# RWKV inverse, levels 1 to 5: two chunks of a head share a 128x128 product, and the inverse is kept in halves

## The edit

At level l the diagonal blocks have the width w = 2^l. From level 1 to 5 the inverse is stored in two halves of 128x256: the even blocks of columns of all four problems, and the odd ones. `ld` multiplies the odd rows of the strict part, for the two chunks of a head side by side (`LTS`, copied by ScalarE), by all four 64-column pieces of the even half, two products of 128x128 in place of four; the terms between the two chunks are masked out. Only the odd half is turned, by two transposes. `dx` is two products. VectorE adds the result to the even half and writes it into the layout of the next level, ScalarE copies the odd half there. Level 1 is now done like the others, with a turned half from TensorE in place of one made by VectorE in `gram`. The masks for the new layout are built once, ahead of the first unit, by 35 small products and two copies. Level 6 stays as it was.

```diff
...
 
-RW_ACT = ["turned"] + [f"dt{l}" for l in range(2, LEVELS + 1)] + ["rhs0", "sa0", "y0", "rhs1", "sa1", "y1"]
+RW_ACT = ["turned", "low"] + [f"dt{l}" for l in range(1, LEVELS + 1)] + ["rhs0", "sa0", "y0", "rhs1", "sa1", "y1"]
 RW_DVE = ["ar", "inv0"] + [f"{s}{l}" for l in range(1, LEVELS + 1) for s in ("x", "d")] + ["gf", "state"]
...
     CU, EP = sb("CU", [P, 2, 129], 152), sb("EP", [P, 2, 129], 153.0625)
-    LT, DI, DT = sb("LT", [P, 4, P], 154.25), sb("DI", [P, 4, P], 156.25), sb("DT", [P, 4, P], 158.25)
+    LT, DT = sb("LT", [P, 4, P], 154.25), sb("DT", [P, 4, P], 158.25)
+    DIS = [sb("DI0", [P, 4 * P], 137)[:, :], sb("DI1", [P, 4 * P], 156.25)[:, :]]
+    LTS = [sb("LTA", [P, 2 * P], 135)[:, :], sb("LTB", [P, 2 * P], 136)[:, :]]
     XI, ET = sb("XI", [P, 4, P], 160.25), sb("ET", [P, 4, P], 162.25)
     GTR, FTR = sb("GTR", [P, 4, P], 154.25), sb("FTR", [P, 4, P], 156.25)
...
         def wide(w, s):
 
             return w[:, s, :, :].rearrange("p k n -> p (k n)").rearrange("p (k n) -> p k n", k=4)
+
+        def block_half(a, t):
+
+            return a[:, t * 256:(t + 1) * 256]
+
+        def grown(a, l):
+
+            w = 2 ** l
+            if l + 1 < LEVELS:
+                return a.rearrange("p (s g t o) -> p g s t o", s=2, t=2, o=w)
+            return a.rearrange("p (g s t o) -> p g s t o", s=2, t=2, o=w)
+
+        def by_next(a, l):
+
+            return a.rearrange("p (g s o) -> p g s o", s=2, o=2 ** l)
+
+        def lower_of(l, q):
+
+            return LT[:, q, :] if l == LEVELS else LTS[l % 2][:, q * P:(q + 1) * P]
+
+        def turned_bank(l):
+
+            return M[1][:, :] if l == LEVELS else M[1][:, 0:256]
 
         def dup_views(dst, s):
 
...
                     decays(0)
+                elif what == "masks":
+                    act.wait_ge(mask_pe, 1)
+                    act.activation(cb("level", 4 * P, 1), M[0][:, :], ACT.Copy)
+                    act.activation(cb("level", i=5), M[1][:, 0:P], ACT.Copy).then_inc(mask_done, 1)
 
...
                     act.activation(EM[:, i, :], CU[:, i, 1:129], ACT.Exp, scale=KAPPA, bias=NKMID[:, i:i + 1])
                 act.activation(IMID, NKMID, ACT.Exp).then_inc(prep_act, 1)
+
+            def low_half(l):
+
+                w = 2 ** l
+                src = LT[:, :, :].rearrange("p a (b t o) -> p t (a b) o", t=2, o=w)[:, 1, :, :]
+                return act.activation(LTS[l % 2].rearrange("p (g o) -> p g o", o=w), src, ACT.Copy)
 
             def rwkv(u, stage):
...
                                    M[3][:, 256:260], ACT.Copy).then_inc(rw_act, 1)
-                elif stage.startswith("ld") and stage != "ld1":
-                    act.wait_ge(rw_flip, u * (LEVELS - 1) + int(stage[2:]) - 1)
-                    act.activation(DT[:, :, :], M[1][:, :].rearrange("p (a n) -> p a n", a=4), ACT.Copy)\
+                elif stage == "gram":
+                    act.wait_ge(rw_low, u + 1)
+                    low_half(1).then_inc(rw_act, 1)
+                elif stage.startswith("ld"):
+                    l = int(stage[2:])
+                    if l < LEVELS:
+                        act.wait_ge(rw_dve, step(RW_DVE, f"d{l - 1}" if l > 1 else "inv0", u))
+                        act.activation(grown(DIS[(l + 1) % 2], l)[:, :, :, 1, :], by_next(block_half(DIS[l % 2], 1), l), ACT.Copy)
+                        if l + 1 < LEVELS:
+                            low_half(l + 1)
+                    act.wait_ge(rw_flip, u * LEVELS + l)
+                    probs = 4 if l == LEVELS else 2
+                    act.activation(DT[:, 0:probs, :], turned_bank(l).rearrange("p (a n) -> p a n", a=probs), ACT.Copy)\
                        .then_inc(rw_act, 1)
...
                     le = [M[h][:, :].rearrange("p (c w n) -> p c w n", c=2, w=2) for h in range(2)]
                     for h in range(2):
-                        mark(dve.tensor_tensor(LT[:, 2 * h:2 * h + 2, :], le[h][:, :, 0, :],
-                                               cb("su").unsqueeze(1).broadcast_to((P, 2, P)), ALU.mult))
+                        ins = dve.tensor_tensor(LT[:, 2 * h:2 * h + 2, :], le[h][:, :, 0, :],
+                                                cb("su").unsqueeze(1).broadcast_to((P, 2, P)), ALU.mult)
+                    ins.then_inc(rw_low, 1)
                     for h in range(2):
                         mark(dve.tensor_tensor(XI[:, 2 * h:2 * h + 2, :],
                                                M[2 + h][:, 0:256].rearrange("p (c n) -> p c n", c=2),
                                                cb("level").unsqueeze(1).broadcast_to((P, 2, P)), ALU.mult))
                     settle()
                     idb = IDENT.unsqueeze(1).broadcast_to((P, 4, P))
-
-                    done(dve.tensor_tensor(DI[:, :, :], XI[:, :, :], idb, ALU.add))
-                    mark(dve.tensor_tensor(DT[:, :, :], LT[:, :, :],
-                                           cb("level0t").unsqueeze(1).broadcast_to((P, 4, P)), ALU.mult))
-                    for h in range(2):
-                        mark(dve.tensor_tensor(ET[:, 2 * h:2 * h + 2, :], le[h][:, :, 1, :],
-                                               cb("iu").unsqueeze(1).broadcast_to((P, 2, P)), ALU.mult))
-                    settle()
-                    mark(dve.tensor_tensor(DT[:, :, :], DT[:, :, :], idb, ALU.add))
+                    quads = lambda a: a.rearrange("p a (b t o) -> p t a b o", t=2, o=2)
+
+                    for t in range(2):
+                        ins = dve.tensor_tensor(block_half(DIS[1], t).rearrange("p (a b o) -> p a b o", a=4, o=2),
+                                                quads(XI[:, :, :])[:, t, :, :, :], quads(idb)[:, t, :, :, :], ALU.add)
+                    done(ins)
+                    for h in (1, 0):
+                        ins = dve.tensor_tensor(ET[:, 2 * h:2 * h + 2, :], le[h][:, :, 1, :],
+                                                cb("iu").unsqueeze(1).broadcast_to((P, 2, P)), ALU.mult)
+                        if h == 1:
+                            ins.then_inc(rw_et, 1)
+                    mark(ins)
                 elif stage.startswith("ld"):
                     pe()
-                    done(dve.tensor_tensor(XI[:, :, :], M[2][:, :].rearrange("p (a n) -> p a n", a=4),
-                                           cb("level", i=int(stage[2:])).unsqueeze(1).broadcast_to((P, 4, P)),
-                                           ALU.mult))
+                    l = int(stage[2:])
+                    k = 4 if l == LEVELS else 2
+                    if u == 0 and l == 1:
+                        dve.wait_ge(mask_done, 1)
+                    done(dve.tensor_tensor(XI[:, 0:k, :], M[2][:, 0:k * P].rearrange("p (a n) -> p a n", a=k),
+                                           cb("level", i=l).unsqueeze(1).broadcast_to((P, k, P)), ALU.mult))
                 elif stage.startswith("dx"):
                     pe()
 
-                    last = stage == f"dx{LEVELS}"
-                    if not last:
-                        done(dve.tensor_tensor(DI[:, :, :].rearrange("p a n -> p (a n)"), M[0][:, :],
-                                               DI[:, :, :].rearrange("p a n -> p (a n)"), ALU.add))
+                    l = int(stage[2:])
+                    if l < LEVELS:
+                        done(dve.tensor_tensor(grown(DIS[(l + 1) % 2], l)[:, :, :, 0, :], by_next(M[0][:, 0:256], l),
+                                               by_next(block_half(DIS[l % 2], 0), l), ALU.add))
                     else:
                         done(dve.tensor_tensor(DT[:, :, :].rearrange("p a n -> p (a n)"), M[1][:, :],
                                                DT[:, :, :].rearrange("p a n -> p (a n)"), ALU.add))
...
 
             def setup(what):
-                if what == "lora":
+                if what == "masks":
+                    pe.wait_ge(gates, 2)
+                    pe.wait_ge(late_in, 16)
+                    for l in range(1, LEVELS):
+                        o = M[(l - 1) // 4][:, (l - 1) % 4 * P:(l - 1) % 4 * P + P]
+                        mm(o, IDB, IDB, start=True)
+                        for j in range(l):
+                            mm(o, IDB, cb("level", i=j))
+                            ins = mm(o, cb("level", i=j), IDB, stop=j == l - 1)
+                    ins.then_inc(mask_pe, 1)
+                elif what == "lora":
                     pe.wait_ge(kn_sqrt, 3)
                     pe.wait_ge(evac[0], EV[V_BLOCK])
...
                 elif stage.startswith("ld"):
                     l = int(stage[2:])
                     after_dve("inv0" if l == 1 else f"d{l - 1}")
-                    for p in range(4):
-                        ins = mm(M[2][:, p * P:(p + 1) * P], LT[:, p, :], DI[:, p, :], start=True, stop=True)
-                    if l > 1:
-                        ins.then_inc(rw_pe, 1)
-                        for p in range(4):
-                            ins = pe.transpose(M[1][:, p * P:(p + 1) * P], DI[:, p, :], IDENT)
```

(24 more changed lines are left out.)

## The computation

```python
def step(state, inp):
    r_t, w_t, k_t, v_t, a_t, b_t = inp
    sa = jnp.einsum('bhvk,bhk->bhv', state, a_t)
    state = (state * w_t[:, :, None, :] + sa[..., None] * b_t[:, :, None, :]
             + v_t[..., None] * k_t[:, :, None, :])
    return state, jnp.einsum('bhvk,bhk->bhv', state, r_t)

p_a, p_b, p_c, p_d = _split(h @ w_in[l], (A_COLS, B_COLS, C_COLS, D_COLS))
y_a = _rwkv7_mix(p_a, ...)
y_b, y_c, y_d = ...                       # sparse attention, band attention, retention
mix = jnp.concatenate([y_a, y_b, y_c, y_d], axis=-1) @ w_out[l]
...                                       # norm, gated MLP with w_up and w_down, norm
```

## The kernel as it stood

| what | value |
|---|---|
| time, median of 3 runs | 1390.85 us |
| span of the profiled execution | 1387.6 us |
| TensorE busy over the span | 1310.5 us (94%) |
| VectorE busy over the span | 983.9 us (71%) |
| ScalarE busy over the span | 564.8 us (41%) |
| from 284 to 341 us, about one unit: TensorE, VectorE, ScalarE busy | 55.04, 46.49, 21.61 of 57 us |
| from 284 to 341 us: granted TensorE clock, transfer rate | 1.00, 202 GB/s |

### One profiled run, no edit

How to read it: one execution, slowest core, us unless ns; L and a number is a source line. 1 busy time by engine, 2 the same in 40 slices (tenths; PEclk the granted TensorE clock), 3 DMA queues, 4 the chain that set the end, 5 groups by cost and what they waited for, 6 DMA issues and landing times.

```text
span 1387.6 us, 20251 instructions
## 1 busy us (share of the span) xinstructions
PE 1310.5 (94%) x7449; PEld 1133.3 (82%) x7449; DVE 983.9 (71%) x1273; ACT 564.8 (41%) x789; POOL 120.5 (9%) x208
## 2 busy tenths in 40 slices
PE   1988989999998999998999999999999999999996
PEld 1877888989787677787888888888888888888885
DVE  5677588887879878567788898756666566645456
ACT  1000533342433435444645455544545454333332
POOL 4332111101101110000001000000000000000000
PEclk9898999999999999999999999999999999999999
DMA  9999876757567665753788887666666657765653
GB/s 354 385 384 385 295 251 212 245 171 240 173 207 266 218 215 183 263 192 93 224 264 288 292 274 246 184 192 189 183 190 181 196 171 252 256 194 192 192 196 107
DMA packets 143199, 318.96 MB, mean 230 GB/s; under 512 B 12223, under 2 KB 19745, under 8 KB 142241
## 3 DMA queue, kind: packets, MB, share of 16 engines
q1 hardware_dynamic: 114672, 213.23, 47.7%
q0 software_dynamic: 28464, 104.89, 22.0%
HBM read 315.98 MB, written 2.10 MB: 229 GB/s over the span
## 4 chain that ended last, share of the span: by engine, by line
PE 77%; DVE 12%; DMA 7%; issue 2%; ACT 2%; POOL 0%; DVEq 0%; POOLq 0%; ACTq 0%
PE M L1506 43%; PE G L1506 33%; DMA MODA<-in_w_mod_dram 6%; DVE ACC L899 4%; DVE WLO L880 2%; DMA MODR<-in_w_mod_dram 1%; ACT WHI L542 1%; PE M L1683 1%; DVE SC L1174 0%; PE M L1789 0%; DVE SM L1172 0%; DVE SM L1186 0%; PE M L1924 0%; DVE X L1283 0%; POOL MODR L476 0%
## 5 line engine op out<-in xcount | busy, mean ns | idle before, releaser
L880 DVE TENSOR_TENSOR WLO<-RAW,WHI 128x1024 fp32r<-128x1024 f32 x180 | 218.9, 1222 | 150.8 <-ACT WHI L542 149.6
L1506 PE MATMUL G<-HH,WHI 128*128 128x512 f32 (+2 forms) x1376 | 310.1, 346 | 0.4 <-ACT WHI L542 0.4
L884 DVE TENSOR_TENSOR WLO<-RAW,WHI 128x1024 fp32r<-128x1024 f32 x174 | 212.1, 1222 | 112.3 <-ACT WHI L548 112.2
L542 ACT ACTIVATE WHI<-RAW 128x1024 fp32r<-128x1024 f32 x180 | 189.5, 1059 | 197.7 <-PE M L1506 126.8
L1506 PEld LDWEIGHTS G<-HH,WHI 128*128 128x128 f32 (+1 forms) x1376 | 231.7, 190 | 27.2 <-issue 3.7
L548 ACT ACTIVATE WHI<-RAW 128x1024 fp32r<-128x1024 f32 x174 | 183.3, 1057 | 164.8 <-PE G L1506 94.0
L1506 PE MATMUL G<-HH,WLO 128*128 128x256 f32 (+1 forms) x1040 | 193.9, 283 | 0.0
L1506 PE MATMUL M<-HH,WHI 128*128 128x512 f32 x704 | 176.3, 392 | 0.0
L1506 PEld LDWEIGHTS G<-HH,WLO 128*128 128x128 f32 (+1 forms) x1040 | 160.1, 190 | 6.9
L899 DVE SCALAR_TENSOR_TENSOR ACC<-MODR,SM,ACC 128x1024 f32<-128x1024 f32 x118 | 150.7, 1278 | 14.0 <-DMA MODR<-in_w_mod_dram 11.8
L1506 PE MATMUL G<-WHI,HH 128*128 128x512 f32 x448 | 150.9, 402 | 0.0
(11 more groups left out here) (299 smaller groups left out, 1456.0 us busy)
## 6 DMA issues: line engine op xcount, KB each, us to landing
RAW<-in_w_up_dram SPq DMA_DIRECT2D x176, 512.0 KB, 4.5
MODR<-in_w_mod_dram POOLq DMA_DIRECT2D x160, 512.0 KB, 5.3
RAW<-in_w_in_dram SPq DMA_DIRECT2D x88, 512.0 KB, 5.6
RAW<-in_w_down_dram SPq DMA_DIRECT2D x88, 512.0 KB, 4.4
MODA<-in_w_mod_dram POOLq DMA_DIRECT2D x32, 512.0 KB, 13.7
RAW<-in_w_out_dram SPq DMA_DIRECT2D x32, 512.0 KB, 4.5
X<-in_x_dram SPq DMA_DIRECT2D x2, 1024.0 KB, 8.2
XR<-in_x_dram POOLq DMA_DIRECT2D x2, 1024.0 KB, 6.2
```

Source lines behind the costliest of these rows:

```text
L542: act.activation(split_weights(n)[0], RAW[:, s, :, :], ACT.Copy).then_inc(hi_done, 1)
L880: dve.tensor_tensor(low, RAW[:, s, :, :], high.bitcast(f32), ALU.subtract).then_inc(lo_done, 1)
L884: dve.tensor_tensor(WLO[:, s, :, :], RAW[:, s, :, :], WHI[:, s, :, :].bitcast(f32), ALU.subtract).then_inc(lo_done, 1)
L1506: return pe.matmul(out_, l, r, start=start, stop=stop, skip_group_check=True)
```

## On the chip

The edit saved 1.5% of the run time.

The changed kernel takes 1368.49 us (median of four runs, 1366.31 to 1370.30), against 1389.74 us for the kernel before (median of four, 1386.14 to 1393.17). The ratio is 0.985 with a 95% interval of 0.9833 to 0.9868: 21 us less, between 18 and 23.

The account below looks back on a forecast made before the run. The prediction took TensorE to bound the RWKV stretch. It summed 20.4 us of removed work less 2.5 for masks and 4 for waits on VectorE to 14 us saved, giving 1377 us, range 1369 to 1387.

Parts of the forecast that it names:

- the path and the main term: Inverse levels in the RWKV stretch: TensorE bounds them; halved products and transposes save 5.1 us a unit, 20.4 us for four.
- TensorE's wait for VectorE at levels 3 and 4: Levels with a second modulation sum: VectorE needs 4.6 us, TensorE waits about 0.6 us each, some 4 us over eight.
- the masks, priced at 2.5 us on the path: Mask building, done once: 35 small matmuls cost 3.9 us at most, taken as 2.5 us.
- 0.67 us for level 1: Level 1 of each unit: loses 0.89 us of products, gains two transposes of 0.22 us; saving counted as 0.67 us.
- The other side: Levels: short strided runs double VectorE's and ScalarE's small operations, copies come late; 5.4 us a level, about 1399 us; slower 0.05.

## Looking back

### Why the prediction was right in direction and too small in size

**Right: the path and the main term.** The prediction said that TensorE sets the pace of the inverse's levels, that a level would fall from 5.1 to 4.0 us, and that four units would lose 20.4 us of TensorE work. The trace shows levels of 3.97 us after the change where nothing else holds them. The main cause of the 21 us is this halved TensorE work: with it issued again, and nothing else changed, the kernel took 1386.2 us instead of 1368.5, and a level took 5.09 us again.

**Wrong in size: TensorE's wait for VectorE at levels 3 and 4, priced at 4 us.** This was the largest miss; about 0.9 us was lost to it. VectorE was to need 4.6 us at a level with two modulation sums, against 4.0 us of TensorE, so that TensorE waits 0.6 us at each of eight such levels (4.8 us, taken as 4). The 4.6 us added the mean durations of the groups. In a chain of steps the next one starts before the record of the last one ends, and a step costs less than its duration:

```profile
306.30 0.42 DVE L1115 TENSOR_TENSOR XI<-M,CBT 128x256 f32<-128x256 f32 x1
306.63 1.27 DVE L946 SCALAR_TENSOR_TENSOR ACC<-MODR,SM,ACC 128x1024 f32<-128x1024 f32 x1
307.83 1.22 DVE L927 TENSOR_TENSOR WLO<-RAW,WHI 128x1024 fp32r<-128x1024 f32 x1
308.96 0.42 DVE L1122 TENSOR_TENSOR DI<-M,DI 128x256 f32<-128x256 f32 x1
309.30 1.27 DVE L946 SCALAR_TENSOR_TENSOR ACC<-MODR,SM,ACC 128x1024 f32<-128x1024 f32 x1
310.49 0.42 DVE L1115 TENSOR_TENSOR XI<-M,CBT 128x256 f32<-128x256 f32 x1
```

These are VectorE's instructions from level 3's masking step to level 4's in the third unit after the change (start, duration in us). Each starts 0.07 to 0.09 us before the one ahead ends, so the loop from 306.30 to 310.49 is 4.19 us, not 4.6. TensorE kept its pace beside it: in the chain level 3 runs from 305.54 to 309.51, 3.97 us, and in the first unit levels 3 and 4 take 3.97 us each as well.

The wait itself was rightly foreseen. In the fourth unit the chain of waits (start, duration in us) leaves TensorE at level 2 and follows VectorE's loop through levels 3 and 4, until level 5's products start at 365.60 us:

```profile
358.61 1.22 DVE WLO L927
...
361.27 1.27 DVE ACC L946
...
362.80 1.22 DVE WLO L927
364.01 1.19 DVE ACC L946
365.20 0.35 DVE DI L1122
365.60 0.71 PE M L1560 x4
```

From one weight split (WLO) to the next is again 4.19 us, and levels 3 and 4 take 4.09 and 4.19 us there, from one level's first product to the next level's, where level 2 took 3.89. In the second unit level 3 takes 4.19 us, and TensorE then waits 0.7 us for the adding step. What this cost is seen from the first product of level 2 to that of level 6: units two to four lost 4.1, 4.4 and 3.9 us there, where four times the 1.11 us of halved work make 4.4. So about 0.9 us is missing, nearly all of it in the two units where VectorE stands in the chain. It was near the edge all the same: with 3.9 us a unit added to VectorE alone, the listed wait of TensorE for the adding step grew from 0.7 to 7.1 us and the kernel took 1377.6 us.

The Trainium skill, Vector Engine (DVE) Microarchitecture Reference, section Measured stream behaviour on trn2, gives built-in operations 1.0417 ns a column plus about 75 ns after queue overlap; an estimate from that page is 0.34 us for 256 columns. The trace agrees: the masking step starts at 306.30 and its successor at 306.63, though its record says 0.42 us.

**Wrong: the masks, priced at 2.5 us on the path.** The size was near: the 35 small products that build the masks took 2.1 us of TensorE. But they run where VectorE's and ScalarE's steps set the start of the first unit and TensorE has time to spare: it waits 2.5 us for the first inverse with them and 3.0 us without. The chain into the first unit after the change (start, duration in us) holds no product between 171.2 and 191.6 us; its last part is:

```profile
186.96 1.28 DVE ACC L946
188.25 1.14 DVE WLO L927
189.38 0.67 DVE LT L1088 x2
190.05 0.67 DVE XI L1092 x2
```

With the masks supplied as constants the kernel took 1367.3 us against 1368.5, within the spread of the runs.

**Missing: VectorE's work in the first stage.** The prediction counted 0.67 us for level 1. Before the change the chain through the third unit's first level was VectorE alone, with the making of the first turned inverse (DT) in it (start, duration in us):

```profile
305.21 0.69 DVE DI L1050
305.91 0.60 DVE DT L1051
306.51 0.67 DVE ET L1054 x2
...
307.81 0.68 DVE XI L1060
308.50 1.19 DVE ACC L899
309.69 1.14 DVE WLO L880
310.82 0.61 DVE DI L1068
```

From the first write of LT to level 2's first product it took 7.7 us (303.76 to 311.48) before and 6.4 us (295.06 to 301.41) after, 1.4 us less; in the second and fourth unit it was 1.3 and 1.5 us. The steps that made DT by mask left VectorE, and TensorE took over with two transposes of 0.22 us together. That is why units two to four saved 5.4 to 5.8 us instead of 5.1, although VectorE held some of their levels. With the removed TensorE work issued again this stretch was still 0.5 to 0.6 us shorter than before in each of the three units.

**Missing, the other way: TensorE's clock in the first unit of the profiled execution.** This unit saved 1.9 us only. The windows of the changed kernel (length, busy time and instructions of PE, PEld, DVE, ACT, POOL, then granted clock, transfer share, GB/s) show the engine at half its rate, 1.2 of 2.4 GHz, for some 10 us:

```profile
186.00:190.00 4.00, 3.08 (x28) 2.67 (x28) 3.90 (x6) 0.34 (x1) 1.06 (x2) 1.00 1.01 381
190.00:194.00 4.00, 2.44 (x17) 2.44 (x18) 3.33 (x10) 2.49 (x5) 0.00 (x0) 0.86 0.81 283
194.00:198.00 4.00, 4.00 (x20) 4.00 (x20) 1.12 (x1) 0.00 (x0) 0.53 (x1) 0.50 0.63 191
198.00:202.00 4.00, 4.00 (x20) 4.00 (x20) 0.50 (x2) 0.72 (x2) 0.00 (x0) 0.50 0.00 0
202.00:206.00 4.00, 4.00 (x32) 4.00 (x31) 3.50 (x5) 1.62 (x3) 0.53 (x1) 0.86 0.10 11
```

Before the change the low stretch was shorter:

```profile
190.00:194.00 4.00, 1.09 (x9) 1.03 (x9) 3.97 (x9) 0.00 (x0) 0.53 (x1) 0.97 0.95 351
194.00:198.00 4.00, 4.00 (x25) 4.00 (x24) 3.27 (x5) 0.00 (x0) 0.53 (x1) 0.61 0.24 72
198.00:202.00 4.00, 4.00 (x36) 4.00 (x37) 0.76 (x2) 0.00 (x0) 0.00 (x0) 1.00 0.64 185
```

From 190 to 204 us the mean granted clock is 0.63 after and 0.88 before; over 14 us that is, as an estimate, (0.88 - 0.63) x 14 = 3.5 us of full-rate work, about as much as the first unit fell short of the other three. In both kernels the clock falls behind a wait of TensorE for the first inverse, 2.9 us before and 2.5 us after. Why it stays low longer is not settled. The mask products are not the cause: without them the clock was again 0.50 from 194 to 202 us. With either engine's removed work put back the low stretch was short. Nor is it shown to belong to the change, as each kernel has one profile: thirteen runs of the kernel before had mean clocks of 0.977 to 0.983, the four of the changed kernel 0.977 to 0.982, and at 0.982 the times are 1385.9 to 1388.7 us against 1366.3. So the 3.5 us belong to the 19.0 us between the profiled pair; that they are in the 21 us between the medians is not shown.

**The other side did not come.** The strongest way to a slower kernel was that steps in short runs of columns take twice as long and the copies on ScalarE come late. VectorE's adding step took 0.42 us at every level, from writing in runs of 2 columns to runs of 32, ScalarE's copy of the odd half 0.42 us, and TensorE has no wait for a copy on ScalarE among its waits in the levels. By the Trainium skill, Vector Engine (DVE) Microarchitecture Reference, section Measured stream behaviour on trn2, a port of VectorE keeps its full rate as long as its elements come in runs of at least two adjacent 4-byte words that start on an 8-byte boundary. The trace agrees down to the runs of two that the adding step writes at level 1, at 0.42 us; no run here shows such a step with single words.

In sum, for the profiled pair: 20.4 us of TensorE work, 0 for the masks, about 1.2 us more in units two to four (2.1 from VectorE's work in the first stage less the 0.9 of its waits), less 3.5 us of lower clock in the first, makes 18.1 us; 18.4 us were measured in the four units.

### What to carry to other kernels

Where an engine sets the pace, work taken from it comes back one to one until the engine behind it takes over: here 4.4 us of 4.4 in the levels of one unit, and 3.9 in one where VectorE took over. Put each side's work back alone to see how near that is. To judge whether a helper engine still fits, take the distance between starts in a dense chain, not the mean duration of a group: here 0.34 us against 0.42 for a step of 256 columns, and 4.19 us against 4.6 for a level, which made a forecast loss of 4 us of about 0.9. The mask products cost nothing because their engine waited there in any case, so look at the chain at the place where set-up work would go before giving it a price.

### What the runs showed of the hardware

In all five profiles the granted clock fell to half, 1.2 of 2.4 GHz, behind a wait of TensorE for the first inverse of 2.5 to 3.0 us. By the mean clocks of the windows it stayed there for about 3 us in three of them (the kernel before, and the changed one with either engine's removed work put back) and for about 10 us in two (the changed kernel with its masks built on the chip and with masks as constants); over the same 14 us the difference is worth about 3.5 us, as estimated above. The four runs of the changed kernel had mean clocks of 0.977 to 0.982 and times of 1370.3 to 1366.3 us, in the same order. VectorE's adding steps and ScalarE's copies of the odd half that write in runs of only 2 columns of 4 bytes cost the same 0.42 us as those in runs of 32. VectorE's records overlap in the dense chain shown above: a record of 0.42 us is followed by the next 0.33 to 0.34 us after its start, one of 1.22 or 1.27 us after 1.13 to 1.20 us.
